# Four units of the output projection multiplied in fp32 ahead of the tail

**Trace summary.** How to read it: one execution, slowest core, us unless ns; L and a number is a source line. 1 busy time by engine, 2 the same in 40 slices (tenths; PEclk the granted TensorE clock), 3 DMA queues, 4 the chain that set the end, 5 groups by cost and what they waited for, 6 DMA issues and landing times. The chain is left out here.

```text
span 1122.9 us, 13348 instructions; the slowest of 8 cores (1115.1 to 1122.9 us)
## 1 busy us (share of the span) xinstructions
PE 1024.1 (91%) x5075; PEld 731.3 (65%) x5075; DVE 794.6 (71%) x1205; ACT 638.5 (57%) x993; POOL 17.8 (2%) x23
## 2 busy tenths in 40 slices
PE   6987999999999899999999879999999999989785
PEld 5575877878777688887888545655555555554342
DVE  5568577685764434346465469899999999999774
ACT  6465465564644223233354348887677776787663
POOL 0005000000000000000000000000000000000000
PEclk9989999999999899999999988999999999989997
DMA  8473222323222333235444866999999999999993
GB/s 259 163 179 111 76 76 75 114 77 111 76 75 76 123 111 115 75 118 183 150 163 175 315 213 217 339 342 339 335 343 338 335 345 338 327 348 339 325 346 82
DMA packets 35590, 231.48 MB, mean 206 GB/s; under 512 B 4911, under 2 KB 5167, under 8 KB 8389
## 3 DMA queue, kind: packets, MB, share of 16 engines
q1 hardware_dynamic: 35527, 230.64, 61.3%
HBM read 230.08 MB, written 2.07 MB: 207 GB/s over the span
## 5 line engine op out<-in xcount | busy, mean ns | idle before, releaser
L1753 DVE TENSOR_TENSOR far_lo<-ffn_raw,far_hi 128x1024 fp32r<-128x1024 f32 x290 | 335.0, 1218 | 23.0 <-ACT far_hi L1747 22.7
L1747 ACT ACTIVATE far_hi<-ffn_raw 128x1024 fp32r<-128x1024 f32 x290 | 285.5, 1048 | 36.3 <-DMA ffn_raw<-in_ffn 29.9
L350 PE MATMUL bank<-h_hi,w_hi 128*128 128x512 f32 x512 | 212.5, 415 | 10.6 <-DVE w_lo L540 10.6
L299 DVE TENSOR_TENSOR w_lo<-w_raw,w_hi 128x512 fp32r<-128x512 f32 x237 | 154.4, 695 | 82.2 <-ACT w_hi L293 81.9
L350 PE MATMUL bank<-h_lo,w_hi 128*128 128x512 f32 x512 | 201.1, 393 | 0.0
L350 PE MATMUL bank<-h_hi,w_lo 128*128 128x512 f32 x512 | 200.7, 392 | 0.0
L293 ACT ACTIVATE w_hi<-w_raw 128x512 fp32r<-128x512 f32 x240 | 140.2, 624 | 76.1 <-PE bank L350 69.5
L1683 PE MATMUL bank<-far_hi,h_parts 128*66 128x512 f32 x352 | 138.9, 395 | 0.0
L1684 PE MATMUL bank<-far_hi,h_parts 128*66 128x512 f32 x352 | 138.5, 393 | 0.0
L1687 PE MATMUL bank<-far_lo,h_parts 128*66 128x512 f32 x352 | 110.5, 395 | 6.9 <-DVE far_lo L1753 6.9
L350 PEld LDWEIGHTS bank<-h_hi,w_hi 128*128 128x128 f32 x512 | 97.2, 190 | 28.6 <-DVE w_lo L540 10.6
(11 more groups left out here) (319 smaller groups left out, 1343.6 us busy)
## 6 DMA issues: line engine op xcount, KB each, us to landing
ffn_raw<-in_ffn SPq DMA_DIRECT2D x145, 1024.0 KB, 16.6
w_raw<-in_weights SPq DMA_DIRECT2D x60, 1024.0 KB, 5.0
x_t<-in_x_t SPq DMA_DIRECT2D x3, 1024.0 KB, 13.5
far_once<-in_ffn SPq DMA_DIRECT2D x3, 1024.0 KB, 10.7
w_raw<-in_weights SPq DMA_DIRECT2D x8, 256.0 KB, 12.0
bias_rows<-bias_row SPq DMA_DIRECT2D x10, 149.0 KB
bias_tab<-bias_rows SPq DMA_DIRECT2D x10, 132.0 KB
x_t<-in_x_t SPq DMA_DIRECT2D x2, 512.0 KB, 5.7
```

Source lines behind the costliest of these rows:

```text
L299: nc.vector.tensor_tensor(w_lo[:, q % RING, :], raw_quarter(q), w_hi[:, q % RING, :].bitcast(F32), ALU.subtract).then_inc(lo_done, 1)
L350: m = nc.tensor.matmul(PB[n % 2][:], a[:, s, c], b[:, k, :], start=(k == 0 and i == 0), stop=(k == KT - 1 and i == 2))
L1747: nc.scalar.activation(f_hi[:, q % FRING, :], far_half(q), ACT.Copy).then_inc(far_hi_done, 1)
L1753: nc.vector.tensor_tensor(f_lo[:, q % FRING, :], far_half(q), f_hi[:, q % FRING, :].bitcast(F32), ALU.subtract)\
```

**Starting point.**

- time, median of 2: 1124.6 us (1123.64 to 1125.56)
- the profiled execution's own time: 1124.72 us
- its span, slowest core: 1122.9 us (the cores 1115.1 to 1122.9)
- PE busy: 1024.1 us, 91%
- DVE busy: 794.6 us, 71%
- ACT busy: 638.5 us, 57%
- softmax items: about 640 to 670 us
- tail: from about 672 us to the end

**Computes.**

```python
mix = jnp.concatenate([o_dn, o_dil, o_nsa], axis=-1)     # 6 + 4 + 6 heads of 128
x = x + jnp.einsum('bsm,md->bsd', mix, w_out[l])         # 2048 x 2048
h = rmsnorm(x, norm2_g[l])
u = causal_dwconv(jnp.einsum('bsd,df->bsf', h, ffn_up[l]), ffn_conv[l])    # 2048 x 11264
u_gate, u_val = jnp.split(u, 2, axis=-1)
x = x + jnp.einsum('bsf,fd->bsd', jax.nn.silu(u_gate) * u_val, ffn_down[l])  # 5632 x 2048
return rmsnorm(x, final_g)
```

**Modification.** The output projection's rows that belong to heads 0 to 3 (one unit for each of the four column blocks) come first in the weight list. They are loaded into the places `raw0` to `raw3`. Sixteen plain fp32 products take them: two while ACT applies Gelu, two while DVE copies the compressed keys, one in each of items 1 to 11 of the sparse heads, and one ahead of the last values. ACT copies each of the four results into `x1_part`. SyncE refills the four places within the same stage. In the tail an output block has three units, and its accumulation begins with a product of the identity and `x1_part`. The places used once are two, and lie at positions 6 and 7.

```diff
-FAR_ONCE = 3
+FAR_ONCE = 2
...
-BLOCK_UNITS = [KT // 4] * (CB + N_UPB) + [FT // 4] * CB
-N_FFN = sum(BLOCK_UNITS)
+EARLY = CB
+BLOCK_UNITS = [KT // 4 - 1] * CB + [KT // 4] * N_UPB + [FT // 4] * CB
+N_FFN = EARLY + sum(BLOCK_UNITS)
...
-        FAR_FIRST = ["once0", "raw0", "raw1", "raw2", "once1", "once2", "raw3"] + [f"h{i}" for i in range(FAR - RAW)]
+        FAR_FIRST = [f"raw{i}" for i in range(RAW)] + [f"h{i}" for i in range(2)] + ["once0", "once1"] \
+            + [f"h{i}" for i in range(2, FAR - RAW)]
+        FIRST_ORDER = [FAR_FIRST.index(p) for p in ["raw0", "raw1", "raw2", "once0", "once1", "raw3"] + FAR_RING[RAW:]]
...
+        def wait_far_free(sp, f):
+            before = max(e for e in range(f) if far_place(e) == far_place(f))
+            if before < EARLY:
+                sp.wait_ge(far_used, before + 1)
+            else:
+                sp.wait_ge(far_lo_done, 2 * (before - EARLY + 1))
...
+            PART_BANK = (X, PQ, X, PQ)
+            def part_step(pe, n):
+                d, k = divmod(n, 4)
+                if k == 0:
+                    wait_far(pe, d)
...
+                m = nc.tensor.matmul(PART_BANK[d][0:NQ, :], mix[:, k, :], far_slot(d)[:, k * QW:(k + 1) * QW],
+                                     start=(k == 0), stop=(k == 3))
+                if k == 3:
+                    m.then_inc(far_used, 1)
+            def take_part(act, d):
+                act.wait_ge(far_used, d + 1)
+                nc.scalar.activation(x1_part[:, d * QW:(d + 1) * QW], PART_BANK[d][0:NQ, :], ACT.Copy).then_inc(part_a, 1)
...
-                load_far(sp, len(FAR_FIRST))
+                load_first_far(sp)
+                load_far(sp, len(FAR_FIRST) + EARLY)
...
                 m.then_inc(mid_ps, 1)
+                part_step(pe, 0)
+                part_step(pe, 1)
...
                 m.then_inc(cm_ps, 1)
+                part_step(pe, 2)
+                part_step(pe, 3)
...
                         scores(pe, i + 2)
+                    if i > DIL_H:
+                        part_step(pe, 3 + i - DIL_H)
                     turn_probs(pe, i)
...
+                part_step(pe, 15)
                 trio_values(pe, N_TRIO - 1)
...
+                        if b < UP0 and hh == 0:
+                            nc.tensor.matmul(acc[0:NQ, :], cst[0:NQ, K_ID, 0:NQ], x1_part[:, b * QW:(b + 1) * QW],
+                                             start=True, stop=False)
+                            pe.wait_ge(mix_lo, 1)
```

More of the change, by code:

```diff
@@ L392, in program @@
         far_in = {}
-        far_once = [nc.alloc_sbuf_tensor_at("far_once0", [P, UNIT], F32, offset=tab_at)]
-        FAR_FIRST = ["once0", "raw0", "raw1", "raw2", "once1", "once2", "raw3"] + [f"h{i}" for i in range(FAR - RAW)]
-        FAR_RING = [p for p in FAR_FIRST if not p.startswith("once")]
+        x1_part = nc.alloc_sbuf_tensor_at("x1_part", [NQ, D_MODEL], F32, offset=tab_at)
+        far_once = []
+        FAR_FIRST = [f"raw{i}" for i in range(RAW)] + [f"h{i}" for i in range(2)] + ["once0", "once1"] \
+            + [f"h{i}" for i in range(2, FAR - RAW)]
+        FAR_RING = [f"raw{i}" for i in range(RAW)] + [f"h{i}" for i in range(FAR - RAW)]
+        FIRST_ORDER = [FAR_FIRST.index(p) for p in ["raw0", "raw1", "raw2", "once0", "once1", "raw3"] + FAR_RING[RAW:]]
         def far_place(f):
@@ L411, in wait_far, with load_first_far @@
             engine.wait_ge(arrived, before + 16 * sum(far_place(e) == far_place(f) for e in range(f + 1)))
-        def load_far(sp, last):
-            for f in range(far_loaded[0], last):
-                p = far_place(f)
[L416 to L421, removed]
+        def wait_far_free(sp, f):
[4 more added lines that the diff above has]
+                sp.wait_ge(far_lo_done, 2 * (before - EARLY + 1))
+        def load_first_far(sp):
+            for f in FIRST_ORDER:
+                p = far_place(f)
+                if p == "once0":
                     wait_split(sp, ("mlp", 7))
@@ L427, in load_far @@
                 sp.dma_start(far_slot(f), t["ffn"][f, :, :]).then_inc(far_in[p][0], 16)
+            far_loaded[0] = len(FAR_FIRST)
+        def load_far(sp, last):
+            for f in range(far_loaded[0], last):
+                wait_far_free(sp, f)
+                sp.dma_start(far_slot(f), t["ffn"][f, :, :]).then_inc(far_in[far_place(f)][0], 16)
             far_loaded[0] = max(far_loaded[0], last)
@@ L445, in program @@
             far_in.update((f"h{i}", (s, 16)) for i, s in enumerate((*x_in, g1_in, const_in, pad_in)))
-            far_in.update((f"once{i}", (s, 32)) for i, s in enumerate((small_in, bias_in, first_in[0])))
+            far_in.update((f"once{i}", (s, 32)) for i, s in enumerate((small_in, bias_in)))
             far_in.update((f"raw{i}", (s, 16 * (len(range(i, len(STREAM), RAW)) - (i < 2)))) for i, s in enumerate(raw_in))
@@ L1208, in program @@
             cb_hl = nc.alloc_sbuf_tensor_at("cmp_parts", [P, 2, CMP_STRIDE, 2 * NC2], F32R, offset=parts_at_byte)
-            far_once.extend(nc.alloc_sbuf_tensor_at(f"far_once{i}", [P, UNIT], F32, offset=parts_at_byte + 4 * (i - 1) * UNIT)
-                            for i in (1, 2))
+            far_once.extend(nc.alloc_sbuf_tensor_at(f"far_once{i}", [P, UNIT], F32, offset=parts_at_byte + 4 * i * UNIT)
+                            for i in range(FAR_ONCE))
             sb(c3, "parts_arena", [P, (parts_at_byte - nc.sbuf_base) // 4 + 2 * UNIT])
@@ L1228, in program @@
             (par4, pt_zero, vtr_ps, vt_a, att_s, att_e, att_p, att_t, att_pt, att_o, dil_o, cb_v, cb_hi, mid_a, mid_ps, mid_t,
-             cm_ps, cm_v, c_s, c_m, c_e, c_p, c_t, c_pt, c_o, near_a, nsa_o) = sems(
+             cm_ps, cm_v, c_s, c_m, c_e, c_p, c_t, c_pt, c_o, part_a, nsa_o) = sems(
                 "att_", "par_in pt_zero v_turned vt_copied scores exp probs turned pt_copied out dil_taken cmp_blocks cmp_hi "
                 "cmp_mid cmp_mid_turned cmp_mid_copied cmp_ps cmp_taken cmp_scores cmp_max cmp_exp cmp_probs cmp_turned "
-                "cmp_pt cmp_out near nsa_taken")
+                "cmp_pt_and_near cmp_out part_taken nsa_taken")
             VALUES = [n for n in range(2 * DN_H, N_KV) if n % 2 and not KV_CMP <= n < KV_CMP + 4]
@@ L1359, in pair_after @@
                 return n // 2 if kind == "own" and STREAM[u][0] == "kv" else None
+            PART_BANK = (X, PQ, X, PQ)
[3 more added lines that the diff above has]
+                    wait_far(pe, d)
+                    if d == 0:
+                        pe.wait_ge(mid_a, 1)
+                        pe.wait_ge(dil_o, DIL_H)
+                    elif d == 1:
+                        pe.wait_ge(c_m, 1)
+                    elif d == 2:
+                        pe.wait_ge(c_pt, 1)
+                        pe.wait_ge(part_a, 1)
+                    else:
+                        pe.wait_ge(part_a, 2)
+                m = nc.tensor.matmul(PART_BANK[d][0:NQ, :], mix[:, k, :], far_slot(d)[:, k * QW:(k + 1) * QW],
[5 more added lines that the diff above has]
+                nc.scalar.activation(x1_part[:, d * QW:(d + 1) * QW], PART_BANK[d][0:NQ, :], ACT.Copy).then_inc(part_a, 1)
             @block.sync
@@ L1433, in _ @@
                         pe.wait_ge(c_p, 1)
-                        pe.wait_ge(dil_o, DIL_H)
+                        pe.wait_ge(part_a, 1)
                         for j in range(NSA_H):
@@ L1478, in _ @@
                         nc.scalar.activation(lc[:], lc[:], ACT.Exp).then_inc(c_e, 1)
+                    if i == DIL_H:
+                        take_part(act, 0)
                     if i > DIL_H:
                         copy_turned(act, i - 1)
+                    if i == DIL_H + 6:
+                        take_part(act, 1)
+                    if i == DIL_H + 10:
+                        take_part(act, 2)
                     if i == DIL_H + 3:
@@ L1486, in _ @@
                 nc.scalar.activation(near[:].rearrange("p j n -> p (j n)"), PB[0][:, 0:NSA_H * NQ], ACT.Copy)\
-                    .then_inc(near_a, 1)
+                    .then_inc(c_pt, 1)
+                take_part(act, 3)
             @block.vector
@@ L1602, in _ @@
                 dve.wait_ge(c_o, 1)
-                dve.wait_ge(near_a, 1)
+                dve.wait_ge(c_pt, 2)
                 nc.vector.tensor_tensor(mix[:, DN_H + DIL_H:, :], near[:],
@@ L1618, in program @@
             g_hl = sb(c5, "ffn_g_parts", [P, FT, 2 * OWN], F32R)
+            assert nc.sbuf_base >= tab_at + 4 * D_MODEL
+            sq, taken = sb(c5, "squares", [NQ, QW]), sb(c5, "block_taken", [P, 2, QW])
+            u, tap, gf = sb(c5, "ffn_u", [P, 2, JB, OWN]), sb(c5, "ffn_tap", [P, 2, JB, OWN]), sb(c5, "ffn_gf", [P, JB, OWN])
+            h2_hl, h2f = sb(c5, "h2_parts", [P, 2, KT, NQ], F32R), sb(c5, "h2_block", [P, JB, NQ])
+            assert nc.sbuf_base >= parts_at_byte + 8 * UNIT
             x1 = sb(c5, "x1", [NQ, D_MODEL])
-            h2_hl, h2f = sb(c5, "h2_parts", [P, 2, KT, NQ], F32R), sb(c5, "h2_block", [P, JB, NQ])
```

(31 more changed lines are left out.)

**After the run.** About level: a run takes 0.47% less time than it did.

| | before | changed |
|---|---|---|
| time, median of the runs compared | 1123.6 us (1121.5 to 1125.6) | 1118.4 us (1116.1 to 1121.0) |
| ratio, 95% interval | | 0.9953 (0.9940 to 0.9967) |
| the profiled execution's own time | 1124.72 us | 1118.27 us |
| its span, slowest core | 1122.9 us | 1116.4 us (the cores 1108.3 to 1116.4) |
| PE, DVE, ACT busy | 1024.1, 794.6, 638.5 us | 1028.0, 785.5, 629.8 us |

The kernel became faster by 0.5%, some 5 us (4 to 7 by the interval); the two profiled executions are 6.4 us apart. The slowest core is core 3 before and core 7 after, so single stretches differ by a few tenths for that reason too.

The account below looks back on a forecast made before the run. The stream of weights was taken to end last: 1124.6 us less 9 (14 off the stream, minus 5 for the longer stage), less a little for what compute holds back, gives 1117 us; 1109 to 1124.5 us in 8 cases of 10.

Parts of the forecast that it names:

- The stream sets the end: In the kernel's last part, DMA engines never rest from about 704 us, at about 338 GB/s; the stream ends last.
- The gap ahead of the tail closes: Between 664 and about 700 us, some 19 us unused by the stream; refills inside the softmax items use that gap.
- 14 us off the stream, 9 after 5 us for the longer stage: By 704 us some 25 units arrive, not 20.6: 4.5 units at 3.1 us, 14 us; 9 us sooner after lengthening.
- The 5 us taken off the stream for the longer stage: The softmax items' lengthening, 5 us, was subtracted from the stream's 14 us, leaving it 9 us sooner.
- The stage lengthens by 5 us: In the softmax items PE needs some 2.6 us for an item that takes 2.0; lengthening 5 us in all.
- The strongest case against: Early products in the items run at half clock, 16 x 1.91 = 31 us; 16 us lengthen the path: 1127 us.
- Compute sooner by 2.6 us at the start of the up blocks: In the tail PE drops 11 us and adds about 3.5 us; compute starts up blocks 2.6 us sooner (7.6 - 5).

**Why the prediction was nearly right, and where its sum was not.**

**The main cause.** The kernel became faster by 0.5% (some 5 us; 1124.7 to 1118.3 us in the two profiled executions) because the stream of weights, which runs to the end, rests less: counted from the last projection, the DMA engines rested 31.0 us before and 24.6 us after, 6.4 us less, and the cores ended 6.5 us sooner. The refills inside the softmax stage carry this. With these refills alone moved back into the tail the kernel took 0.9992 of the time before (0.9975 to 1.0008), against 0.9953 with them, although PE's tail was as short as in the changed kernel.

**The stream sets the end: right.** The forecast read this from DMA share 1.00 beside a DVE that had slack in the down blocks. The changed kernel still shows 340 GB/s and a share of 1.00 from 900 to 1000 us. The Trainium skill, "HBM Reference", Specifications (TRN2), gives each of two cores that share a memory about 358 GB/s; the trace, with 338 to 340 GB/s, comes within 6% of it.

**The gap ahead of the tail closes: right.** The DMA share at 664 us went from 0.03 to 1.00, and the rest in the whole stage from 10.3 to 0.5 us.

**14 us off the stream, 9 after 5 us for the longer stage: too large, and this is the step that failed.** The forecast had 25 units arrive by 704 us instead of 20.6, which is 4.4 more (its sum took 4.5). Added up over windows from 600 us, all transfers came to 24.9 MB before and 27.3 MB after, the mean of eight cores: 2.2 units (of 1.05 MB) more, 6.9 us of stream. The tail's rest was larger than before, not smaller. Two things were missing.

- A unit that had been loaded into a place of its own at 603 us, while the DMA engines had slack anyway, was counted as if nothing had been lost with it. The rest in the 30 us ahead of the last projection's end grew from 11.7 to 14.1 us, 2.4 us.
- The tail's gaps did not close. The forecast had the stream run without rest from the refills on. Before the change PE took a unit in 2.8 us (two halves at 1.39) against 3.1 us for a load, so it outran the stream, and from 704 us the DMA share was 1.00. But the output blocks of the changed kernel hold three units and an identity product. On PE's timeline these products start every 9.4 us, which is 3.1 us a unit:

```profile
690.85 1.02 PE L1739 MATMUL bank<-x_part,cst 66*66 66x512 f32 x2
...
700.27 1.02 PE L1739 MATMUL bank<-x_part,cst 66*66 66x512 f32 x2
...
709.70 1.02 PE L1739 MATMUL bank<-x_part,cst 66*66 66x512 f32 x2
```

  With more units in store at the start, the places are full, and the stream can go no faster than they come free. The rest in the output and first up blocks stayed at 9.3 us (8.6 before). That PE time there reaches the end was shown by 32 further products in the output blocks, 7.3 us of PE: the rest grew by 8.9 us and the time by 8.6 us. PE does not idle there (36.00 us busy of 36 from 704 to 740 us), so it is its pace, and not late splits, that frees the places. With the refills undone the rest there fell to 0.6 us, since places were empty. So an early load takes away rest in one stretch and adds some in the next: four refills, 12.4 us of stream, were worth 4.4 us by the times and 2.7 us by the rests.

The ledger: 9.8 us of rest gone in the stage, 2.4 back in the projections, 0.7 back in the blocks after it, 0.4 later, leaves 6.4 us but for rounding.

**The 5 us taken off the stream for the longer stage: no such term showed, and this was luck.** The 2.2 more units by 704 us are 6.9 us of stream, and the cores ended 6.5 us sooner, so next to nothing more was lost to the longer stage, through which the stream ran without rest. A gain of 14 that should have been 7 and a deduction of 5 that should have been near 0 left 9, close to the measured 5 to 6.5 us. The forecast time of 1117 us, against 1118.4, is nearer than its terms.

**The stage lengthens by 5 us: it was 3.0 us** (42.3 to 45.3 us from the last projection to the split of `mix`). With 12 of the 16 early products left out it was 1.7 us shorter, for 10.3 us of PE. The forecast reckoned each item at its busy time at the full clock, and a product at 1.02 us where the next one starts after 0.86 us. It missed that the items before the change ran partly at half of the clock: the granted clock was 0.50 from 648 to 652 us. The extra products keep it at 1.00; without the twelve, with PE busy 1.54 of 4 us and then 2.28 of 4 us, it fell to 0.68 and 0.50 again. The strongest case against, all products at 1.91 us, had the sign of this effect wrong. By the Trainium skill, "TensorE: Matmul & The Clock Gate", section "What's actually happening", the clock is throttled by default and activity releases it; the trace agrees, with 0.50 in the items without the twelve products and 1.00 with them.

**Compute sooner by 2.6 us at the start of the up blocks: it was 4.7 us.** The first product of the up blocks came 91.2 us after the last projection before and 86.5 us after. The output blocks became 7.7 us shorter, as forecast (7.6 us), and the stage grew by 3.0 us instead of 5. At the last product of the up blocks 2.9 us were left (348.7 to 345.8 us). It did not set the end: without the early refills that first product came at 85.9 us, and the time was still 0.9992 of the one before.

**The wait of ACT and DVE for the transposes** was not foreseen: 9.9 us of ACT's time in four waits against 1.9 us. Transposing after the first half of a block instead of the third took it to 5.5 us and the ratio to 0.9945, a difference from 0.9953 that its interval (0.9927 to 0.9964) does not separate. It is left open whether it costs anything.

**What to carry to other kernels.**

Where a stream sets the end, add up the time that it rests, over all stretches up to where it saturates, and include slack that the old placing used. An early load is worth its full length only while free places remain behind it; once the store is full, the stream takes the pace of whoever frees the places. Work put into an engine's idle time can cost much less than its length, and less still if it keeps that engine's clock up: look at the granted clock of the stretch, not only at its busy share.

**What was not expected of the hardware.**

Twelve fp32 products that take 10.3 us of PE lengthened a stage in which PE, without them, was busy 32.9 of 43.6 us, by 1.7 us only. Some 4.7 us went into PE's idle time, and most of the rest was won back because the granted clock stayed at 1.00 where it otherwise fell to 0.50. After an fp32 product of 128x512 the next instruction starts 0.86 us later, after an fp32r one of that size 0.23 us: nearly 4 to 1.

```profile
660.73 1.02 PE L1390 MATMUL bank<-ffn_raw,mix 128*66 128x512 f32 x2
661.59 0.41 PE L1277 MATMUL bank<-cst,att_lg 66*128 66x66 f32 x4
...
693.08 0.39 PE L1745 MATMUL bank<-far_hi,mix_parts 128*66 128x512 f32 x1
693.31 0.40 PE L1746 MATMUL bank<-far_hi,mix_parts 128*66 128x512 f32 x1
```

The Trainium skill, "FP8 and Floating Point Precision", TensorE Precision Notes, gives true fp32 four passes through the array; the trace, with 0.86 to 0.23 us, comes near that.
